# A two-block transformer kernel on one core: two steps of the opening's second input tile moved ahead of the first chunk's second half, and six of the last quarter's eight down tiles formed in pairs by Strassen's products

### What is the reference?

```python
# first block, the part at the opening
mod_l = (s_lat @ w_mod[l] + b_mod[l])[:, None, :]
sh1, sc1, g1, sh2, sc2, g2 = jnp.split(mod_l, 6, axis=-1)
h = _modulate(_rms(x, norm1_g[l]), sh1, sc1)
p = h @ w_in[l]
...
# second block, its end
h = rms_norm(x, norm2_g[l])
u = causal_dwconv(jnp.einsum('bsd,df->bsf', h, w_up[l]), ffn_conv_w[l])
gate, up = jnp.split(u, 2, axis=-1)
x = x + jnp.einsum('bsf,fd->bsd', jax.nn.gelu(gate) * up, w_down[l])
return rms_norm(x, final_g)
```

### Which lines change?

Opening: TensorE first works steps k = 0 and 1 of the first two query tiles, then the first half of the second group of modulation rows, and then the rest of step 0. The second input tile's value before rounding is kept in a bank of PSUM, as the first one's was.

Last quarter: tiles 0 to 5 are taken as three pairs by the seven products (21 products), in an order of their own, with tile 6 as a plain tile behind the three first products and tile 7 in two halves at the end, as before. VectorE forms the operand sums of this quarter too (hidden halves and weight sums), adds the parts to x, and adds squares as tiles are finished; ScalarE rounds the extra operands. The down weights come as three chunks of pairs and one of the two plain tiles. The main parts of the diff:

```diff
+LAST_PAIRS, LAST_TILE = 3, (KD - 2, 0)
+def last_order():
+    out = [(p, 1) for p in range(LAST_PAIRS)] + [LAST_TILE]
+    out += [(0, 2), (1, 2), (0, 5), (0, 6), (0, 3), (0, 7), (1, 5), (0, 4)]
+    out += [(1, 6), (1, 3), (1, 7), (2, 5), (1, 4)]
+    return out + [(2, n) for n in (6, 3, 7, 2, 4)]
+LAST_ORDER = last_order()
+LAST_Y, LAST_X = (4, 5, 0), (1, 2, 7)
+LAST_SUMS = {(0, 3): 5, (0, 7): 7, (1, 5): 6, (0, 4): 3}
+LAST_SQUARES = {(1, 6): (1,), (1, 7): (2,), (1, 4): (3,), (2, 7): (4,), (2, 4): (5, 6)}
+LAST_TILES = (KD - 2, *range(KD - 2))
...
+def part_bank(q, p, n):
+    if n in (5, 3):
+        return 6
+    if n == 2:
+        return 7 if q < SEVEN else LAST_X[p]
+    return 4 + p % 2 if q < SEVEN else LAST_Y[p]
...
# TensorE, opening
+            for i in range(2):
+                for k in range(2):
+                    qkv_step(k, i)
+            mod_rows_tile(1, (0,))
             for k in range(KD):
-                for i in range(QL + KL):
+                for i in range(2 if k < 2 else 0, QL + KL):
                     last = qkv_step(i, k)
                     if k == KD - 1:
                         done(last)
-                    if k % 2 == 0 and k < 6 and i == 2:
+                    if k == 0 and i == 2:
+                        mod_rows_tile(1, (1,))
+                    if k == 1 and i == 2:
+                        mod_tile(1)
+                    if k in (2, 4) and i == 2:
                         mod_rows_tile(k // 2 + 1)
-                    if k % 2 == 1 and k < 7 and i == 0:
+                    if k in (3, 5) and i == 0:
                         mod_tile(k // 2 + 1)
...
# TensorE, last quarter
             def last_down(last_half):
                 q = SEVEN
-                o2 = open_tile("ff_o", q, 0), open_tile("ff_o", q, 1)
-                for k in range(FQ):
-                    pe.wait_ge(lo_done, SPLITS["ff", q, k] + 1)
-                    for i in range(2):
-                        last = mm3(o2[i], down_block(i, k), ffx(k, slice(0, T)), k == 0, k == FQ - 1)
-                        if k == FQ - 1:
-                            done(last)
-                for j in range(2, KD - 1):
-                    o = open_tile("ff_o", q, j)
+                for p, n in LAST_ORDER:
+                    if (p, n) != LAST_TILE:
+                        part(q, p, n)
+                        continue
+                    o = open_tile("ff_o", q, KD - 2)
                     for k in range(FQ):
-                        last = mm3(o, down_block(j, k), ffx(k, slice(0, T)), k == 0, k == FQ - 1)
+                        pe.wait_ge(lo_done, SPLITS["ff", q, k] + 1)
+                        last = mm3(o, down_block(KD - 2, k), ffx(k, slice(0, T)), k == 0, k == FQ - 1)
                     done(last)
...
# VectorE, end of the hidden tiles of a quarter
+                low_terms(q, FK - 1)
                 if q == SEVEN:
                     continue
-                low_terms(q, FK - 1)
...
# VectorE, last quarter
-            dve.wait_ge(part_done, SEVEN * len(PRODUCTS))
-            for j in range(KD - 1):
-                residual(j, ("ff_o", SEVEN, j), RES_LAST)
-                add_square(3, j, sq_acc3, sq_last, 4)
+            for p, m in LAST_ORDER:
+                if (p, m) == LAST_TILE:
+                    residual(KD - 2, ("ff_o", SEVEN, KD - 2), RES_LAST)
+                    continue
+                add_part(SEVEN, p, m)
+                if (p, m) == (1, 2):
+                    weight_sum(SEVEN, 1, 3)
+                if (p, m) in LAST_SUMS:
+                    weight_sum(SEVEN, 2, LAST_SUMS[p, m])
+                for i in LAST_SQUARES.get((p, m), ()):
+                    add_square(3, i, sq_acc3, sq_last, 4)
```

More of the change, by code:

```diff
@@ L49 @@
 SECTIONS = [("s1", 19, True), ("mod_b", 16, False), ("wo", 2, True), ("w_out", 4, True),
-            ("w_in_2", 14, True), ("w_out_2", 6, True), ("ffn", 39, True)]
+            ("w_in_2", 14, True), ("w_out_2", 6, True), ("ffn", 40, True)]
 B = 128
@@ L277 @@
 PRODUCTS = product_order()
+LAST_PAIRS, LAST_TILE = 3, (KD - 2, 0)
[5 more added lines that the diff above has]
+LAST_ORDER = last_order()
+LAST_PRODUCTS = [step for step in LAST_ORDER if step != LAST_TILE]
+LAST_Y, LAST_X = (4, 5, 0), (1, 2, 7)
+LAST_SUMS = {(0, 3): 5, (0, 7): 7, (1, 5): 6, (0, 4): 3}
+LAST_SQUARES = {(1, 6): (1,), (1, 7): (2,), (1, 4): (3,), (2, 7): (4,), (2, 4): (5, 6)}
+LAST_TILES = (KD - 2, *range(KD - 2))
 OUT_OF = {1: (0, 0), 2: (0, 0), 5: (1, 1), 6: (0, 1), 7: (1, 1), 3: (0, 1), 4: (1, 0)}
@@ L290, in part_count, with part_of_tile @@
 def part_count(q, p, n):
-    return q * len(PRODUCTS) + PRODUCTS.index((p, n)) + 1
+    return q * len(PRODUCTS) + (PRODUCTS if q < SEVEN else LAST_PRODUCTS).index((p, n)) + 1
+def part_bank(q, p, n):
[4 more added lines that the diff above has]
+    return 4 + p % 2 if q < SEVEN else LAST_Y[p]
+def part_of_tile(j):
+    return max(part_count(SEVEN, j // 2, n) for n in ((5, 7, 4) if j % 2 else (1, 2, 6, 3)))
 def ffn_chunks():
@@ L300, in ffn_chunks @@
         out += [("pair", q, p) for p in range(FPAIRS)]
-    return out + [("up", SEVEN, i) for i in range(1, FQ)] + [("down", SEVEN, m) for m in range(KD * FQ * B // CH)]
+    out += [("up", SEVEN, i) for i in range(1, FQ)] + [("pair", SEVEN, p) for p in range(LAST_PAIRS)]
+    return out + [("down", SEVEN, 0)]
 FFN_CHUNKS = ffn_chunks()
@@ L324, in ffn_steps @@
         elif kind == "down":
-            for half in range(2):
-                last = ((2 * i + half + 1) * CH // 2 - 1) // (FQ * B)
-                add(("down", i, half), c, half * CH // 2, CH // 2, ("ff_o", q, last))
+            add(("down", KD - 1), c, FQ * B, FQ * B, ("ff_o", q, KD - 1))
         elif i == 0:
-            for p, n in PRODUCTS:
-                add(("form", q, p, n), c + p, RAW_OF.get(n), FORM, ("part", q, p, n))
+            for p, n in PRODUCTS if q < SEVEN else LAST_ORDER:
+                if (p, n) == LAST_TILE:
+                    add(("down", KD - 2), c + LAST_PAIRS, 0, FQ * B, ("ff_o", q, KD - 2))
+                else:
+                    add(("form", q, p, n), c + p, RAW_OF.get(n), FORM, ("part", q, p, n))
     return steps
@@ L552, in make_plan @@
             p.add("part", q, pair, n, by=("part_done", part_count(q, pair, n)),
-                  bank={2: 7, 5: 6, 3: 6}.get(n, 4 + pair % 2))
+                  bank=part_bank(q, pair, n))
     for i in range(1, FQ):
         up_tiles(SEVEN, i)
-    for j in range(KD):
-        p.add("ff_o", SEVEN, j, by=("resid_done", RES_LAST + j + 1), bank=(6, 7, 4, 0, 1, 2, 3, 4)[j])
+    for pair, n in LAST_ORDER:
+        if (pair, n) == LAST_TILE:
+            p.add("ff_o", SEVEN, KD - 2, by=("resid_done", RES_LAST + 1), bank=7)
+        else:
+            p.add("part", SEVEN, pair, n, by=("part_done", part_count(SEVEN, pair, n)), bank=part_bank(SEVEN, pair, n))
+    p.add("ff_o", SEVEN, KD - 1, by=("resid_done", RES_LAST + 2), bank=LAST_BANKS[0])
     return p
@@ L731, in build @@
         sq_acc2 = at("sq_acc2", R + 56, [P, T])
-        sq_acc3 = at("sq_acc3", R + 88, [P, T])
+        sq_acc3 = at("sq_acc3", R + 8, [P, T])
         router_g = at("router_g", R + 88, [P, KD, 32])
@@ L788, in build @@
         ff_pre = at("ff_pre", R + 12, [P, 2, T])
-        sq_last = at("sq_last", R + 80, [P, 4, T])
+        sq_last = at("sq_last", R + 0, [P, 4, T])
         y_out = at("y_out", R + 16, [P, TT, D])
@@ L807, in build @@
         psum = nc.alloc_psum_tensor("psum", [P, 8, T], F32)
-        first_pre = psum[:, PLAN.bank[TILE["rows", 0]], :]
+        first_pre = [psum[:, PLAN.bank[TILE[name, 0]], :] for name in ("rows", "mod")]
         raw_full = [sem(f"raw_full{i}") for i in range(NRAW)]
@@ L960, in load @@
                 c = CHUNKS[n][1] - FFN_FIRST if CHUNKS[n][0] else -1
-                w = slice(0, 4 * FORM if c >= 0 and FFN_CHUNKS[c][0] == "pair" else CH)
+                w = slice(0, 4 * FORM if c >= 0 and FFN_CHUNKS[c][0] != "up" else CH)
                 sp.dma_start(raw[:, slot, w], stream[n, :, w]).then_inc(raw_full[slot], 16)
@@ L1173, in project, with mod_rows_tile @@
                 return last
-            def mod_rows_tile(g):
-                o = open_tile("rows", g)
-                for half in range(2):
+            def mod_rows_tile(g, halves=(0, 1)):
+                o = open_tile("rows", g) if halves[0] == 0 else bank("rows", g)
+                for half in halves:
                     pe.wait_ge(modin_full[2 * g + half], 16)
@@ L1182, in mod_rows_tile @@
                                   mod_in[2 * g + half][:, k, :], start=k < 4, stop=k >= 4)
-                done(last)
+                if halves[-1] == 1:
+                    done(last)
             def mod_tile(g):
@@ L1907, in down_block @@
             def down_block(j, k):
-                b = j * FQ + k
-                return block_of(step_weights("down", b // 16, b % 16 // 8), b % 8)
+                return block_of(step_weights("down", j), k)
             def last_down(last_half):
```

(67 more changed lines are left out.)

### What does the profiler show before the change?

The page is one execution under the profiler, slowest core; times in us unless marked ns, Lnnn a source line. Parts: engine busy times, 40 slices in busy tenths (PEclk is TensorE's granted clock), DMA queues, the critical chain, the costliest instruction groups (busy, mean ns, idle before and its releaser), DMA issues.

```text
span 1277.7 us, 16609 instructions
## 1 busy us (share of the span) xinstructions
PE 1262.7 (99%) x6439; PEld 942.4 (74%) x6439; DVE 748.0 (59%) x1335; ACT 510.1 (40%) x765; POOL 509.2 (40%) x284
## 2 busy tenths in 40 slices
PE   8999999999999999999999999999999999999998
PEld 6789888766687544444366788888889889889887
DVE  2487986877864434323368458322786586576453
ACT  4353324476333211111156742433454345344343
POOL 3154457277330000000142252544458458548530
PEclk9999999999999899999999999999999999999999
DMA  9534585001257999999942131322123323313301
GB/s 373 239 125 189 199 335 190 33 34 57 76 203 291 357 425 427 426 426 426 427 163 97 67 103 63 132 99 99 52 67 122 107 72 120 131 47 122 122 1 66
DMA packets 34350, 227.13 MB, mean 178 GB/s; under 512 B 3936, under 2 KB 4576, under 8 KB 9440
## 3 DMA queue, kind: packets, MB, share of 16 engines
q1 hardware_dynamic: 31536, 216.63, 44.0%
q10 hardware_dynamic: 1584, 5.24, 1.1%
q0 software_dynamic: 1152, 4.19, 0.9%
HBM read 221.86 MB, written 4.19 MB: 177 GB/s over the span
## 4 chain that ended last, share of the span: by engine, by line
PE 90%; DVE 6%; ACT 2%; DMA 1%; issue 1%; POOL 0%; SPq 0%; DVEq 0%; ACTq 0%
PE psum L1162 22%; PE psum L1164 22%; PE psum L1163 22%; PE psum L1718 13%; PE psum L1493 2%; PE psum L1458 1%; DVE x L2893 1%; DMA x<-in_x 1%; PE psum L1803 1%; DVE psum L3203 1%; PE psum L1700 1%; PE psum L1675 1%; PE psum L1703 1%; PE psum L1181 0%; PE psum L1658 0%
## 5 line engine op out<-in xcount | busy, mean ns | idle before, releaser
L1128 POOL TENSOR_TENSOR log_lo<-raw,log_hi 128x1024 fp32r<-128x1024 f32 (+1 forms) x102 | 181.8, 1808 | 131.1 <-ACT log_hi L2016 130.9
L1077 POOL TENSOR_TENSOR w_lo<-raw,w_hi 128x1024 fp32r<-128x1024 f32 x43 | 106.0, 2465 | 310.8 <-ACT w_hi L2037 305.4
L1162 PE MATMUL psum<-b_hi,log_hi 128*128 128x512 f32 x384 | 149.7, 390 | 0.0
L1164 PE MATMUL psum<-b_hi,log_lo 128*128 128x512 f32 x384 | 149.4, 389 | 0.0
L1163 PE MATMUL psum<-b_lo,log_hi 128*128 128x512 f32 x384 | 149.4, 389 | 0.0
L1081 POOL TENSOR_TENSOR w_lo<-raw,w_hi 128x1024 fp32r<-128x1024 f32 x43 | 112.0, 2605 | 0.0
L2037 ACT ACTIVATE w_hi<-raw 128x2048 fp32r<-128x2048 f32 (+1 forms) x44 | 83.3, 1892 | 43.8 <-PE psum L1164 23.5
L1718 PE MATMUL psum<-ex_ring,xe 128*64 128x512 f32 x424 | 93.2, 594 | 0.0
L1162 PE MATMUL psum<-b_hi,w_hi 128*128 128x512 f32 x224 | 88.5, 395 | 0.2 <-DVE b_lo L2938 0.2
L1164 PE MATMUL psum<-b_hi,w_lo 128*128 128x512 f32 x224 | 87.2, 389 | 0.0
L1163 PE MATMUL psum<-b_lo,w_hi 128*128 128x512 f32 x224 | 87.2, 389 | 0.0
(11 more groups left out here) (513 smaller groups left out, 2968.7 us busy)
## 6 DMA issues: line engine op xcount, KB each, us to landing
raw<-in_stream SPq DMA_DIRECT2D x88, 1024.0 KB, 4.9
ex_ring<-in_stream SPq DMA_DIRECT2D x77, 1024.0 KB, 16.1
ex_more<-in_stream SPq DMA_DIRECT2D x18, 1024.0 KB, 17.2
raw<-in_stream SPq DMA_DIRECT2D x12, 768.0 KB, 4.2
mod_in<-in_stream SPq DMA_DIRECT2D x8, 1024.0 KB, 19.8
x<-in_x SPq DMA_DIRECT2D x4, 512.0 KB, 6.7
x<-in_x ACTq DMA_DIRECT2D x1, 2048.0 KB, 8.5
xt<-h2t ACTq DMA_DIRECT2D x8, 256.0 KB, 3.3
```

The lines of the kernel that those rows point to most:

```text
L1077: nc.gpsimd.tensor_tensor(w_lo[:, slot, w], raw[:, raw_slot, w], w_hi[:, slot, w].bitcast(F32), ALU.subtract)
L1128: nc.gpsimd.tensor_tensor(lo_, src, hi_.bitcast(F32), ALU.subtract).then_inc(w_lo_done, 1)
L1162: mm(o, w[0], x[0], start=start, stop=False, skip_group_check=goes_on)
L1164: return mm(o, w[1], x[0], start=False, stop=stop, skip_group_check=goes_on)
```

### What were the times without the change?

| what | value |
|---|---|
| median of 3 runs (lowest, highest) | 1278.86 us (1278.36, 1280.0) |
| the profiled execution's own time | 1279.63 us |
| its span in the profile | 1277.7 us |
| granted TensorE clock, mean | 0.995 |
| TensorE (PE) busy | 1262.7 us, 99% |
| VectorE (DVE) busy | 748.0 us, 59% |
| ScalarE (ACT) busy | 510.1 us, 40% |
| GpSimd (POOL) busy | 509.2 us, 40% |
| chain that ended last | PE 90%, DVE 6%, ACT 2%, DMA 1%, issue 1% |

### What was predicted before the run?

TensorE, busy 99% of the span, was taken as the bound in both places. Gains of 0.9 us in the opening and 0.9 us in the last quarter sum to 1.8 us, giving 1277.0 us, range 1275.3 to 1279.0 us.

### Did it help?

Run time went up by 0.63%.

The changed kernel takes 1287.03 us (median of 6, 1284.98 to 1290.72) against 1279.32 us (median of 6) for the kernel before: the ratio is 1.0063, with a 95% interval of 1.0048 to 1.0077. It is slower by about 8 us, where 1277.0 us was forecast.

What follows compares the result with a forecast made beforehand.

Steps and rivals of the forecast that it cites:

- two gains of 0.9 us: Opening: TensorE's wait for the first chunk mostly filled, about 0.9 us; last quarter: pairs by seven products, about 0.9 us net.
- VectorE's backlog: Last quarter: VectorE's work after the low terms, some 3.3 us of adds, residual and weight sum, ending at 1246.2 to 1246.9.
- the first pair's product 5: Last quarter: its add by VectorE frees a bank that TensorE wants at about 1245.9; predicted wait roughly 0.7 us.
- a backlog of adds, sums and squares: Slower case: VectorE holds several products about 1 us each and the opening's low part is late; about 1281.5 us, slower 0.08.
- the chunk's wait: Opening: TensorE stands 1.03 us for the first chunk's low half; filling it saves about 0.9 us, 0.1 us allowed for a switch.
- the second input tile's low part: Opening: condition for the gain of about 0.9 us, that this operand is ready by then; the rows did not show it.
- The rates: Last quarter, TensorE: 8.16 us per pair of plain tiles against 7.56 us for seven products; three pairs gain 1.8 us.
- The low terms: Last quarter, VectorE: its two last low terms end 9.15 us after the last up tile's factor, at 1243.6.
- The end: From the last half tiles on: claimed to keep its length.

### Why was the prediction wrong?

The forecast was 1277.0 us, two gains of 0.9 us, one in the opening and one in the last quarter. Measured were 1287.03 us against 1279.32 us for the kernel before. The main cause: VectorE works its queue in order, and the change put the first add of a final-norm square into it ahead of partial results that TensorE was waiting to have added to x. That square came from ScalarE, whose own queue had first to round the last weights of the quarter and load a table. TensorE stood 5.8 us, and then worked 25 steps at half the clock (0.50 granted), which made 8.4 us together in the trace. With only those adds of squares moved behind later parts, the kernel took 1279.43 us, a ratio of 1.0002 (0.9990 to 1.0015) to the kernel before, where the changed one had 1.0063 (1.0048 to 1.0077).

**The step that failed in the last quarter: VectorE's backlog was followed only up to the first pair's product 5.** The prediction summed VectorE's instructions by their durations up to that point and took the rest of the queue to fit between the parts. Durations were not what mattered behind it, but what each instruction waits for. The add of tile 0's square sits directly behind the second pair's product 6. ScalarE's squares sit behind the rounding of all weights, the last of which wait for weight sums of the third pair that VectorE itself makes late (the last one ended at 1255.4); four more roundings take 2.07 us, the table load 1.28 us, tile 6's square and scaled copy and tile 0's square 1.8 us. So VectorE idled from 1255.8 to 1261.1. The prediction did name a backlog of adds, sums and squares as the way to end slower, but as holds of about 1 us on several products, together with a late low part in the opening, ending at 1281.5 us; it was one hold of 5.8 us. The Trainium skill says of these queues that ScalarE and VectorE are "strict FIFO" ("TensorE: Matmul & The Clock Gate", section "Architectural detail: the array is 16× 32×32, not 1× 128×128"); the trace agrees: in 5.4 us of idle time VectorE did not take the two ready parts behind the add.

**A term that was missing: the clock.** The granted clock was 1.00 up to the stop and 0.50 behind it, so that 256-token products started 0.21 us apart instead of 0.12. 25 steps took 5.44 us instead of 3.00: 2.4 us more, by the trace. With the wait filled by 24 products of no use the clock stayed at 1.00 and the quarter took 48.77 instead of 51.04 us in the trace; the times of that run did not resolve the 2.3 us. The Trainium skill ("TensorE: Matmul & The Clock Gate", section "HAM oscillation — how this bites in real kernels") describes this for waits on transfers: a wait between two groups of matmuls that is long enough lets the throttle come back, and the next group starts at the lower clock. The trace agrees for a wait on VectorE, with 5.8 us idle ahead of the 0.50.

**The step that failed in the opening: the chunk's wait was taken for the only thing that held the opening.** The forecast gain was that wait of 1.03 us less 0.1 us for one more switch of operation, on the condition that the second input tile's low part came in time. It did, and the wait was replaced by work. But the third input tile was already just in time before: its first product started 11.30 us after the opening's first product, 0.05 us behind the end of its low part, and that low part hangs on the modulation tile. The change lets TensorE reach the third step earlier while it places that tile later, so that 1.27 us were waited there and the third step began 0.56 us later instead of 0.9 us earlier. With the modulation tile moved ahead as well, the wait went away and the step began after 10.62 us, 0.68 us earlier than before. The opening's part of the change alone took 1280.11 us, a ratio of 1.0006 (0.9994 to 1.0019): no gain that the times show. They leave room for a loss of 2.4 us, but in the trace of that run everything behind the third input tile's start took 1243.70 us against 1244.67 before.

**What held.** The rates: seven half-width products at 1.08 us against 8.16 us for a pair of tiles save 1.80 us for three pairs. The low terms ended 9.13 us after the last factor (9.15 forecast), and TensorE waited 0.64 us for the bank of the first pair's product 5 (0.7 forecast; the forecast named six products and a tile ahead of that point, but its time fits the seven products and a tile that stand there). The end kept its length (12.76 and 12.79 us from the first product of the scaled output). With the adds of squares moved, the last quarter gained 0.89 us, the 0.9 forecast; that gain was there and was buried under the stop. Even so the whole kernel was not measurably faster than before, since 0.9 us less about 0.5 us in the opening lies inside the interval (0.9990 to 1.0015).

### What carries over to other kernels?

When work is put into an engine's in-order queue, look at what each instruction waits for and where that producer stands in its own queue, not only at how long the queue is: a cheap instruction for a later stage, placed early, can stop the loop that feeds the bottleneck. Place such an instruction no earlier than the point at which its operand is surely ready. A wait that is removed is worth only the distance to the next operand that comes just in time, so follow that operand's chain before counting the gain.

### What did the runs show of the hardware beyond that?

One stop of 5.8 us cost 8.4 us, 2.4 us of them because the granted clock was still 0.50 while the next 25 products ran without a gap. In the run with the modulation tile moved ahead the same stop was followed by 28 slow steps, 6.09 us where 3.36 us are the rate at the full clock. Executions of one kernel lay 3 to 6 us apart (changed kernel 1284.98 to 1290.72 us, kernel before 1277.1 to 1282.21 us in the runs beside the experiments). One thing that differs between the profiled executions, each of another kernel, is TensorE's wait for the first token gather: not listed in the kernel before, 2.2 us in the changed kernel, 1.1 us with the opening's part alone, 0.6 us with the modulation tile early. Whether it differs so between executions of one kernel was not measured. Changes under 1 us could be read only from stretches of the traces.
